# Squares of a decoder layer summed on VectorE before one TensorE product, a first shift in two parts, and last residual sums shared with GpSimd

## The chip, the cores and the metric

One Trainium2 chip, one program on 8 cores. Each core computes one prompt sequence of 2048 tokens and 16 of the 128 sample tokens, and no core waits for another. The metric is the device time of the slowest core, in microseconds (us).

## The reference

A layer of a hybrid decoder: feed-forward, mixer, feed-forward, each between two normalizations and steered by a condition `c`.

```python
def rms_norm(x, w):
    y = x32 * lax.rsqrt(jnp.mean(x32 * x32, axis=-1, keepdims=True) + EPS)
    return y * w
def swiglu(h, w_gate, w_up, w_down):
    return (silu(h @ w_gate) * (h @ w_up)) @ w_down
mod = (silu(c) @ w_ada + b_ada).reshape(B, 9, 1, 1024)   # shift, scale, gate for each of three parts
x += 0.5 * g1 * rms_norm(swiglu(modulate(rms_norm(x, pre1), sh1, sc1), ...), post1)
x += gm * rms_norm([RG-LRU | HGRN2](modulate(rms_norm(x, preM), shm, scm) @ w_in) @ w_out, postM)
x += 0.5 * g2 * rms_norm(swiglu(modulate(rms_norm(x, pre2), sh2, sc2), ...), post2)
```

Widths: 1024 model, 2816 feed-forward. Features lie on the partitions, so the mean of squares in `rms_norm` is a sum over 128 partitions and over 8 chunks of 128 features.

## The kernel before

All orders are written out by hand, one instruction stream for each engine, with semaphores between them. Tokens are treated in four blocks of 512, `x` being one tile of 8 chunks by 2048 tokens. A feed-forward (`fi` 0 or 1) has two passes (`half`), each over two blocks; the pass number is `p = 2*fi + half`, 0 to 3. Between passes 1 and 2 lies the mixer (`tensor_prompt` and its partners).

A pass has a gate and up part, and then a down part. In the first, each of 22 pieces `j` of the feed-forward width gives for each of two blocks `bi` eight gate products (L661) and eight up products (L672); ScalarE takes the silu into `sg` (L839), and VectorE multiplies it into `actT` (L983). In the down part TensorE computes 16 groups, numbered `g`, one for each output chunk `dc` and block `bi`, of 22 products each (L705), into the banks pb5 and pb6 in turn. `down_groups` gives their order: the two blocks alternate, but in pass 3 from group 10 on come first the last chunks of block 0 and then those of block 1.

After each group ScalarE copies the bank to `yv` (L857) and squares it into one of four tiles `sq` in bfloat16 (`scalar_square`, L489). In groups 0 to 7 of the passes 0 to 2 it also squares one chunk of `x` of each of the next two blocks. TensorE sums each square with one product by a matrix of 1/1024 (`tensor_squares`, L476): one stream of eight squares for each of two blocks of y (banks pb4 and pb7), and one for each of two blocks of x (pb0 and pb1).

From group 9 on, while the remaining groups run, the next pass's input is made: ScalarE turns the sums of x into `rstd` by Ln and Exp (`scalar_rstd`, L505 and L507). For 16 chunks VectorE multiplies (`vector_scaled`, through `vector_tmp`, L549) into one of two tiles `tmp`, and ScalarE adds the shift (`scalar_shift`, L514), three chunks in each group. In the program of VectorE nothing stands between these 16 chunks in passes 0 and 1. The y streams become `rstd` after the pass (`scalar_half_end`), and the residual of y (L549 and L579) is added during the next pass, or early in the mixer.

The first pass has no pass before it. `tensor_ffn` starts with products of the conditions' weights, `w_ada` (L432): eight pieces for the scale, then eight for the shift, each followed by one square of block 0 or 1. ScalarE then adds 16 shifts (`scalar_first_h`, L534), all of them behind the eighth shift piece and behind the second block's `rstd`. Weights come in by GpSimd's queue into a ring of ten tiles, `x` by SyncE's.

At the end, VectorE adds the residual of the last two blocks (L549, L579, eight chunks each), with the sample tokens' end (L1075) between them, and SyncE stores.

## Time and profile before

| | |
|---|---|
| median of 3 runs | 1450.17 us (1449.55 to 1450.39) |
| the profiled execution: time, span | 1450.51 us, 1449.5 us |
| spans of the eight cores | 1446.2 to 1449.5 us |
| TensorE busy | 1317.3 us, 91% of the span |
| VectorE, ScalarE busy | 619.5 us, 628.9 us |
| GpSimd busy, all of it issues of transfers but four small fills | 255.6 us |

Busy times overlap. A matmul's duration in the rows holds its way through the array; how fast they follow each other is read from starts. "Idle before" is how long the engine had stood still, and behind the arrow stands what ended that. Passes 0 to 3 have their down parts at about 224 to 311, 472 to 554, 1091 to 1183 and 1338 to 1428 us of the span.

### The profile page before, as it was taken

How to read it: one execution, taken by the hardware profiler on the slowest of the kernel's cores; microseconds unless marked ns; L12 is line 12 of the kernel's file. 1: busy time of each engine (PE TensorE's matmuls, PEld its weight loads, DVE VectorE, ACT ScalarE, POOL GpSimd, SP SyncE). 2: the span in 40 equal slices, each digit the busy share in tenths (PEclk: the TensorE clock that was granted, in tenths of full speed). 3: DMA queues.
4: the chain of work that ended last, by engine and by line, in shares of the span. 5: the costliest groups of instructions: out<-in, count | busy, mean ns of one | idle time of the engine just before them, and what ended most of it. 6: DMA issues, size and time to landing. Idle time of an engine off the chain costs nothing.

```text
span 1449.5 us, 24969 instructions; the slowest of 8 cores (1446.2 to 1449.5 us)
## 1 busy us (share of the span) xinstructions
PE 1317.3 (91%) x8353; PEld 628.9 (43%) x8353; DVE 619.5 (43%) x1148; ACT 628.9 (43%) x1071; POOL 255.6 (18%) x487
## 2 busy tenths in 40 slices
PE   1799999999999997877998986899999999999994
PEld 0345444444444443433444443344444444444441
DVE  1312120035422026997777888576630045422006
ACT  3511113461121357787987887742232461111222
...
DMA packets 97852, 151.68 MB, mean 105 GB/s; under 512 B 10176, under 2 KB 32192, under 8 KB 97728
## 3 DMA queue, kind: packets, MB, share of 16 engines
...
q14 instruction: 52, 0.43, 0.1%
...
## 4 chain that ended last, share of the span: by engine, by line
PE 74%; DVE 11%; issue 7%; ACT 3%; DMA 3%; DVEq 1%; POOL 0%; ACTq 0%; POOLq 0%
PE pb L661 21%; PE pb L672 21%; PE pb L705 20%; PE pb L1550 3%; DMA ring<-w_ada 3%; PE pb L1596 2%; DVE regC L2183 2%; PE pb L476 2%; DVE tmp L549 1%; DVE regC L2258 1%; PE pb L432 1%; DVE sg L2106 1%; PE pb L1573 1%; DVE regC L2227 1%; DVE tmp L2089 1%
## 5 line engine op out<-in xcount | busy, mean ns | idle before, releaser
L661 PE MATMUL pb<-regA,ring 128*128 128x512 bf16 x1408 | 335.1, 380 | 2.9 <-ACT regA L534 2.3
L672 PE MATMUL pb<-regA,ring 128*128 128x512 bf16 x1408 | 334.3, 380 | 0.0
L705 PE MATMUL pb<-regC,ring 128*128 128x512 bf16 x1408 | 314.1, 379 | 1.2 <-DVE modpart L450 1.2
L983 DVE TENSOR_TENSOR regC<-sg,pb 128x512 bf16<-128x512 f32 x176 | 121.0, 687 | 403.0 <-PE pb L672 365.6
L839 ACT ACTIVATE sg<-pb 128x512 f32<-128x512 f32 x176 | 104.9, 597 | 411.6 <-PE pb L661 408.4
L672 PEld LDWEIGHTS pb<-regA,ring 128*128 128x128 bf16 x1408 | 138.2, 98 | 167.1 <-issue 2.0
L705 PEld LDWEIGHTS pb<-regC,ring 128*128 128x128 bf16 x1408 | 137.0, 98 | 164.5 <-issue 1.2
L661 PEld LDWEIGHTS pb<-regA,ring 128*128 128x128 bf16 x1408 | 129.5, 97 | 148.8 <-issue 7.8
L1550 PE MATMUL pb<-regA,ring 128*128 128x512 bf16 x640 | 164.6, 404 | 0.0
L857 ACT ACTIVATE regB<-pb 128x512 f32<-128x512 f32 x64 | 38.2, 597 | 203.1 <-PE pb L705 203.0
L549 DVE SCALAR_TENSOR_TENSOR tmp<-xT_sb,Acoef,rstd 128x512 f32<-128x512 f32 x48 | 34.5, 750 | 173.1 <-ACT rstd L507 134.7
L402 POOL DMA_DIRECT2D ring<-w_down x96 | 50.8, 537 | 279.7 <-PE pb L705 183.1
L1550 PEld LDWEIGHTS pb<-regA,ring 128*128 128x128 bf16 x640 | 60.7, 102 | 71.4 <-issue 16.5
L402 POOL DMA_DIRECT2D ring<-w_in x96 | 50.7, 530 | 227.0 <-PE pb L1550 149.4
L402 POOL DMA_DIRECT2D ring<-w_gate x88 | 46.8, 532 | 236.1 <-PE pb L661 192.7
L402 POOL DMA_DIRECT2D ring<-w_up x88 | 46.9, 533 | 167.3 <-PE pb L661 78.9
L1596 PE MATMUL pb<-regB,ring 128*128 128x512 bf16 x256 | 63.0, 392 | 11.1 <-ACT regC L1936 7.9
L402 POOL DMA_DIRECT2D ring<-w_ada x72 | 38.1, 539 | 128.0 <-PE pb L661 66.2
L476 PE MATMUL pb<-sq,ones_d 128*128 128x512 bf16 x128 | 43.9, 404 | 13.6 <-ACT sq L489 13.6
L549 DVE SCALAR_TENSOR_TENSOR tmp<-regB,Gcoef,rstd 128x512 f32<-128x512 f32 x64 | 47.7, 746 | 10.7 <-ACT rstd L507 10.7
L2183 DVE SCALAR_TENSOR_TENSOR regC<-regC,pb 128x128 f32<-128x128 f32 x128 | 44.2, 345 | 10.4 <-DVE regC L2183 0.5
L579 DVE TENSOR_TENSOR xT_sb<-xT_sb,tmp 128x512 f32<-128x512 f32 x64 | 44.3, 692 | 6.7
...
## 6 DMA issues: line engine op xcount, KB each, us to landing
...
```

Source lines behind the costliest of these rows:

```text
L402: pool.dma_start(out=k.ring[i % NR][:, 0:n, :], in_=src).then_inc(k.ld_ring[i % NR], 16)
L476: pe.matmul(bank[:, :], k.ones_d[:], k.sq[i % 4][:], start=(c == 0), stop=(c == 7)).then_inc(k.pe_sq, 1)
L549: dve.scalar_tensor_tensor(k.tmp[i % 2][:], in0, col, k.rstd[r % len(k.rstd)][:], ALU.mult, ALU.mult).then_inc(k.dve_tmp, 1)
L579: dve.tensor_tensor(k.x[:, c, cols], k.x[:, c, cols], k.tmp[i % 2][:], ALU.add).then_inc(k.dve_x, 1)
L661: mm = pe.matmul(pg[:], wg[:, c, :], k.hT[bi][:, c, :], start=(c == 0), stop=(c == 7))
L672: mm = pe.matmul(pu[:], wu[:, c, :], k.hT[bi][:, c, :], start=(c == 0), stop=(c == 7))
L705: mm = pe.matmul(py[:], wd[dc][j // 8][:, j % 8, :], k.actT[bi][:, j, :], start=(j == 0), stop=(j == NJ - 1))
L839: act.activation(out=k.sg[n % 2][:], in_=k.pb[n % 2][:], func=AF.Silu).then_inc(k.act_silu, 1)
L983: dve.tensor_tensor(k.actT[bi][:, j, :], k.sg[n % 2][:], k.pb[2 + n % 2][:], ALU.mult).then_inc(k.dve_act, 1)
L1550: mm = pe.matmul(k.pb[bank][:], w[:, c, :], h[:, c, :], start=(c == 0), stop=(c == 7))
L1596: mm = pe.matmul(bank[:], w[:, c, :], k.mixT[B % 2][:, c, :], start=(c == 0), stop=(c == 7))
L2183: dve.scalar_tensor_tensor(u.St[:, c, :] if c < 7 else S[:], u.St[:, c - 1, :] if c else S[:], u.A8[:, c:c + 1], k.bD[:, c % 4 * 128:c % 4 ...
```

## The change

- In the down parts TensorE no longer sums each square. VectorE adds the squares of a stream in float32 (`vector_y_square`, `vector_x_square`; the sums lie in `sg` and `tmp`), the last addition goes to bfloat16, and TensorE makes one product for each stream (`tensor_x_mean`, `tensor_y_mean`), in pass 3 two for each y stream, the second for the chunk that comes last.
- VectorE's additions stand group by group in its program, and the three `vector_scaled` of a group now stand behind the addition of that group (`vector_next_half`).
- At the start, the shift of the first part is taken in two halves (`vector_first_shift`, banks pb6 and pb7). ScalarE adds the first four shifts ahead of the second block's `rstd`. TensorE's sums of the second block move back and come in pairs, and 18 dummy products (`tensor_warm`) stand between them.
- At the end, 7 of the 16 last residual additions go to GpSimd (`POOL_X`), with results of VectorE's multiplications in `yv`.

```diff
@@ def scalar_first_norm
     if blk == 0:
         scalar_s1_rs(k, 0, k.pb[4][:, 0:NS])
+    else:
+        scalar_first_h(k, range(4))
     scalar_rstd(k, k.pb[blk], summed)
...
+def vector_first_shift(k, part):
+    dve, o = k.nc.vector, 4 * part
+    dve.wait_ge(k.pe_ada, 8 + 4 * (part + 1))
+    dve.tensor_tensor(k.shT[:, o:o + 4, :], ...).then_inc(k.dve_mod if part else k.dve_sh, 1)
...
+POOL_X = ((0, 2, 4, 6), (0, 2, 4))
+def gpsimd_last_x(k):
+    for bi in range(2):
+        cols = slice((2 + bi) * 512, (3 + bi) * 512)
+        for c in POOL_X[bi]:
+            pool.wait_ge(k.dve_tmp, LAST_TMP + 8 * bi + c + 1)
+            pool.tensor_tensor(k.x[:, c, cols], k.x[:, c, cols], k.yv[bi][:, c, :], ALU.add).then_inc(k.pool_x, 1)
...
+def vector_last_residual(k, bi, c):
+    dve.scalar_tensor_tensor(y, y, k.G[2][:, c, 0:1], k.rstd[bi][:], ALU.mult, ALU.mult).then_inc(k.dve_tmp, 1)
+    if c not in POOL_X[bi]:
+        dve.wait_ge(k.dve_tmp, i + 1)
+        dve.tensor_tensor(k.x[:, c, cols], k.x[:, c, cols], y, ALU.add).then_inc(k.dve_x, 1)
...
@@ def tensor_ffn, the start
         for c in range(8):
             tensor_ada(k, 1, c)
-            tensor_squares(k, k.pb[1], c, None)
+            if c >= 3:
+                for i in range(2 * (c - 3), min(8, 2 * (c - 2))):
+                    tensor_squares(k, k.pb[1], i, None)
+                tensor_warm(k, 3 if c < 7 else 6)
@@ def tensor_ffn, the gate and up part
                 if j == 0 and bi == 0 and half == 1:
-                    tensor_down_square(k, fi, 0, 15)
+                    tensor_y_mean(k, p - 1, 1)
@@ def tensor_ffn, the down part
+            else:
+                pe.wait_ge(k.act_ysq, 16 * p + g - 1)
             for j in range(NJ):
...
-            if g:
-                tensor_down_square(k, fi, half, g - 1)
-                if p < 3 and g <= 8:
-                    for b in range(2):
-                        tensor_squares(k, k.pb[b], g - 1, (k.act_silu, 44 * (p + 1)))
+            if p < 3 and g == 8:
+                for b in range(2):
+                    tensor_x_mean(k, p, b)
+            if g and groups[g - 1] == (7, 0):
+                tensor_y_mean(k, p, 0)
...
+def vector_y_square(k, p, bi, dc):
+    last = 6 if p == 3 else 7
+    if not 1 <= dc <= last:
+        return
+    dve.wait_ge(k.act_ysq, 16 * p + y_group(p, bi, dc) + 1)
+    if dc >= 2:
+        dve.wait_ge(k.dve_ysq, y_added(p, bi, dc - 1))
+    acc, sq = stream_acc(k, bi), k.sq[bi]
+    dve.tensor_tensor((sq if dc == last else acc)[:], acc[:], sq[:], ALU.add).then_inc(k.dve_ysq, 1)
...
+def tensor_y_mean(k, p, bi):
+    pe.wait_ge(k.dve_ysq, y_added(p, bi, last))
+    mm = pe.matmul(bank[:], k.ones_d[:], k.sq[bi][:], start=True, stop=(p < 3))
...
@@ def vector_ffn
-        vector_first_scaled(k, 0)
-        vector_ada(k, 1)
+        vector_first_scaled(k, 0, range(8))
+        vector_first_shift(k, 0)
+        vector_first_scaled(k, 1, range(2))
+        vector_first_shift(k, 1)
+        vector_first_scaled(k, 1, range(2, 8))
         dve.wait_ge(k.dve_mod, 2)
         vector_s1(k, 0)
-        vector_first_scaled(k, 1)
...
+        for g, (dc, bi) in enumerate(down_groups(p)):
+            vector_y_square(k, p, bi, dc)
+            if p < 3:
+                vector_next_half(k, fi, half, g)
+            if p == 3 and g == 13:
+                vector_s2(k, 2, k.pe_sdn, 16)
+                vector_last_block(k, 0)
...
+def vector_next_half(k, fi, half, g):
+    if g < 8:
+        for b in range(2):
+            vector_x_square(k, p, b, g)
+    elif p == 2 and g == 8:
+        vector_s2(k, 1, k.pe_wo, 8)
+    elif g >= 10:
+        for i in range(3 * (g - 10), min(16, 3 * (g - 9))):
+            vector_scaled(k, ln, b0 + i // 8, i % 8)
```

TensorE in the down part of pass 0, from the end of group 8 (pb5, of which the sample tokens' products L767 are last) over group 9 (pb6). Before, with a sum for a chunk of y in pb7 and for two of x:

```order
L767 MATMUL pb3<-actsT,ring8 128x16 x6
L476 MATMUL pb7<-sq1,ones_d 128x512
L476 MATMUL pb0<-sq2,ones_d 128x512
L476 MATMUL pb1<-sq3,ones_d 128x512
L705 MATMUL pb6<-regC,ring6 128x512 x8
L705 MATMUL pb6<-regC,ring7 128x512 x8
L705 MATMUL pb6<-regC,ring8 128x512 x6
L476 MATMUL pb4<-sq0,ones_d 128x512
```

Of the changed kernel, where L771 are the down products, L838 the sample tokens' and L939 the sums of x:

```order
L838 MATMUL pb3<-actsT,ring8 128x16 x6
L939 MATMUL pb0<-sq2,ones_d 128x512
L939 MATMUL pb1<-sq3,ones_d 128x512
L771 MATMUL pb6<-regC,ring6 128x512 x8
L771 MATMUL pb6<-regC,ring7 128x512 x8
L771 MATMUL pb6<-regC,ring8 128x512 x6
L771 MATMUL pb5<-regC,ring9 128x512 x8
```

Three sums a group are gone here, and two products stand where the last of them were.

VectorE in the down part of pass 1, over the chunks 3 to 8 of the next input. Before:

```order
L549 SCALAR_TENSOR_TENSOR tmp1<-xT_sb,Acoef1,rstd0 128x512
L549 SCALAR_TENSOR_TENSOR tmp0<-xT_sb,Acoef1,rstd0 128x512
L549 SCALAR_TENSOR_TENSOR tmp1<-xT_sb,Acoef1,rstd0 128x512
L549 SCALAR_TENSOR_TENSOR tmp0<-xT_sb,Acoef1,rstd0 128x512
L549 SCALAR_TENSOR_TENSOR tmp1<-xT_sb,Acoef1,rstd0 128x512
L549 SCALAR_TENSOR_TENSOR tmp0<-xT_sb,Acoef1,rstd1 128x512
```

Of the changed kernel, from group 11 on: L559 is the same multiplication, and L920 adds a square of y to the sum of its stream.

```order
L920 TENSOR_TENSOR sg1<-sg1,sq1 128x512
L559 SCALAR_TENSOR_TENSOR tmp1<-xT_sb,Acoef1,rstd0 128x512
L559 SCALAR_TENSOR_TENSOR tmp0<-xT_sb,Acoef1,rstd0 128x512
L559 SCALAR_TENSOR_TENSOR tmp1<-xT_sb,Acoef1,rstd0 128x512
L920 TENSOR_TENSOR sg0<-sg0,sq0 128x512
L559 SCALAR_TENSOR_TENSOR tmp0<-xT_sb,Acoef1,rstd0 128x512
L559 SCALAR_TENSOR_TENSOR tmp1<-xT_sb,Acoef1,rstd0 128x512
L559 SCALAR_TENSOR_TENSOR tmp0<-xT_sb,Acoef1,rstd1 128x512
```

Each three multiplications now stand behind an addition that waits for ScalarE's square of the group.

VectorE between the last two blocks' residuals. Before, from the end of block 0:

```order
L1075 TENSOR_TENSOR smt<-smt,rs 128x128
L1077 TENSOR_TENSOR smt<-smt,Gcoef2 128x128
L1079 TENSOR_TENSOR xsT_sb<-xsT_sb,smt 128x128
L549 SCALAR_TENSOR_TENSOR tmp0<-regB,Gcoef2,rstd1 128x512
L579 TENSOR_TENSOR xT_sb<-xT_sb,tmp0 128x512
L549 SCALAR_TENSOR_TENSOR tmp1<-regB,Gcoef2,rstd1 128x512
L579 TENSOR_TENSOR xT_sb<-xT_sb,tmp1 128x512
L549 SCALAR_TENSOR_TENSOR tmp0<-regB,Gcoef2,rstd1 128x512
L579 TENSOR_TENSOR xT_sb<-xT_sb,tmp0 128x512
L549 SCALAR_TENSOR_TENSOR tmp1<-regB,Gcoef2,rstd1 128x512
```

Of the changed kernel, where L616 is the multiplication, L620 the addition, and L1250 to L1254 the sample tokens' end:

```order
L1250 TENSOR_TENSOR smt<-smt,rs 128x128
L1252 TENSOR_TENSOR smt<-smt,Gcoef2 128x128
L1254 TENSOR_TENSOR xsT_sb<-xsT_sb,smt 128x128
L920 TENSOR_TENSOR sq1<-sg1,sq1 128x512
L616 SCALAR_TENSOR_TENSOR regB<-regB,Gcoef2,rstd1 128x512 x2
L620 TENSOR_TENSOR xT_sb<-xT_sb,regB 128x512
L616 SCALAR_TENSOR_TENSOR regB<-regB,Gcoef2,rstd1 128x512 x2
L620 TENSOR_TENSOR xT_sb<-xT_sb,regB 128x512
L616 SCALAR_TENSOR_TENSOR regB<-regB,Gcoef2,rstd1 128x512 x2
L620 TENSOR_TENSOR xT_sb<-xT_sb,regB 128x512
```

The addition for the second-last chunk of block 1 (L920) has moved behind the whole residual of block 0. The additions of the chunks 0, 2 and 4 of block 1 (4 chunks in block 0) stand in GpSimd's program, at its end.

## Rows read from the trace of the kernel before

**Rows 1.** The page's chain that ended last, by line.

```profile
PE pb L661 21%; PE pb L672 21%; PE pb L705 20%; PE pb L1550 3%; DMA ring<-w_ada 3%; PE pb L1596 2%; DVE regC L2183 2%; PE pb L476 2%; DVE tmp L549 1%; DVE regC L2258 1%; PE pb L432 1%; DVE sg L2106 1%; PE pb L1573 1%; DVE regC L2227 1%; DVE tmp L2089 1%
```

**Rows 2.** The page's costliest groups: busy us, mean ns | idle before, releaser.

```profile
L705 PE MATMUL pb<-regC,ring 128*128 128x512 bf16 x1408 | 314.1, 379 | 1.2 <-DVE modpart L450 1.2
...
L476 PE MATMUL pb<-sq,ones_d 128*128 128x512 bf16 x128 | 43.9, 404 | 13.6 <-ACT sq L489 13.6
```

**Rows 3.** Busy times by stretch, pass 0's down part (columns as named).

```profile
core 7: us, PE busy (x) PEld busy (x) DVE busy (x) ACT busy (x) POOL busy (x), PEclk, DMA share, GB/s
...
217.00:311.00 94.00, 92.83 (x608) 44.79 (x607) 14.25 (x24) 39.40 (x69) 12.71 (x24) 1.00 0.45 69
```

**Rows 4.** Timeline, TensorE, pass 0 after group 1: start, us, what.

```profile
233.92 0.81 PE L476 MATMUL pb<-sq,ones_d 128*128 128x512 bf16 x3
234.57 4.91 PE L705 MATMUL pb<-regC,ring 128*128 128x512 bf16 x22
```

**Rows 5.** Timeline of the start, TensorE and ScalarE.

```profile
49.11 0.37 PE L432 MATMUL pb<-siluT,ring 128*128 128x17 bf16 x8 [1.50 <-DMA ring<-w_ada]
...
51.32 9.89 ACT L534 ACTIVATE regA<-regB,shiftT 128x512 bf16<-128x512 f32 x16
...
52.17 4.88 PE L661 MATMUL pb<-regA,ring 128*128 128x512 bf16 x8 [2.26 <-ACT regA L534]
...
56.84 3.62 PE L672 MATMUL pb<-regA,ring 128*128 128x512 bf16 x8
...
60.72 1.46 PE L661 MATMUL pb<-regA,ring 128*128 128x512 bf16 x6
```

**Rows 6.** Timeline of group 14, pass 1, ScalarE and VectorE.

```profile
544.28 0.60 ACT L857 ACTIVATE regB<-pb 128x512 f32<-128x512 f32 x1 [1.60 <-PE pb L705]
544.78 0.59 ACT L489 ACTIVATE sq<-pb 128x512 bf16<-128x512 f32 x1
545.25 1.33 ACT L514 ACTIVATE regA<-tmp,shiftT 128x512 bf16<-128x512 f32 x2
546.08 1.42 DVE L549 SCALAR_TENSOR_TENSOR tmp<-xT_sb,Acoef,rstd 128x512 f32<-128x512 f32 x2 [2.54 <-ACT regA L514]
546.92 0.72 ACT L514 ACTIVATE regA<-tmp,shiftT 128x512 bf16<-128x512 f32 x1 [0.34 <-DVE tmp L549]
547.75 0.75 DVE L549 SCALAR_TENSOR_TENSOR tmp<-xT_sb,Acoef,rstd 128x512 f32<-128x512 f32 x1 [0.26 <-ACT regA L514]
```

**Rows 7.** Timeline from pass 1 into the mixer.

```profile
553.95 0.38 PE L476 MATMUL pb<-sq,ones_d 128*128 128x512 bf16 x1
...
555.79 0.69 ACT L505 ACTIVATE rstd<-pb,eps_col 128x512 f32<-128x512 f32 x1
...
561.07 1.10 PE L1514 MATMUL pb<-sq,ones_d 128*128 128x512 bf16 x2 [4.80 <-ACT sq L1778]
```

**Rows 8.** Timeline from pass 0 into pass 1.

```profile
310.76 0.38 PE L476 MATMUL pb<-sq,ones_d 128*128 128x512 bf16 x1
...
313.00 1.28 ACT L839 ACT_TABLE_LOAD   x1 [0.29 <-PE pb L661]
...
319.60 0.56 PE L432 MATMUL pb<-siluT,ring 128*128 128x17 bf16 x14 [1.14 <-ACT rs L917]
```

**Rows 9.** Timeline from pass 2 into pass 3.

```profile
1181.31 0.26 ACT L908 ACTIVATE rs<-pb,eps_col 128x16 f32<-128x16 f32 x1
...
1182.74 0.38 PE L476 MATMUL pb<-sq,ones_d 128*128 128x512 bf16 x1
...
1186.63 0.35 PE L754 MATMUL pb<-hsT,ring 128*128 128x16 bf16 x8
```

**Rows 10.** Timeline of the end, TensorE and VectorE.

```profile
1417.50 0.38 PE L476 MATMUL pb<-sq,ones_d 128*128 128x512 bf16 x1
...
1421.74 0.75 DVE L549 SCALAR_TENSOR_TENSOR tmp<-regB,Gcoef,rstd 128x512 f32<-128x512 f32 x1 [8.19 <-ACT rstd L507]
...
1434.44 0.75 DVE L549 SCALAR_TENSOR_TENSOR tmp<-regB,Gcoef,rstd 128x512 f32<-128x512 f32 x1
...
1445.51 0.69 DVE L579 TENSOR_TENSOR xT_sb<-xT_sb,tmp 128x512 f32<-128x512 f32 x1
```

More of the change, by code:

```diff
@@ L202 @@
 NSS = 6
[L203 removed]
+F1_NORM = 10
 class Carve:
@@ L524, in scalar_first_norm, with scalar_first_h @@
         scalar_s1_rs(k, 0, k.pb[4][:, 0:NS])
+    else:
+        scalar_first_h(k, range(4))
     scalar_rstd(k, k.pb[blk], summed)
-def scalar_first_h(k):
+def scalar_first_h(k, chunks):
     act = k.nc.scalar
-    act.wait_ge(k.dve_mod, 2)
-    for i in range(16):
+    for i in chunks:
+        if i == 0:
+            act.wait_ge(k.dve_sh, 1)
+        elif i == 4:
+            act.wait_ge(k.dve_mod, 2)
         act.wait_ge(k.dve_tmp, i + 1)
@@ L558, in vector_scaled, with vector_first_scaled @@
     vector_tmp(k, k.x[:, c, blk * 512:(blk + 1) * 512], k.A[l][:, c, 0:1], (k.act_h, k.n_dve.h))
-def vector_first_scaled(k, blk):
+def vector_first_shift(k, part):
+    dve, o = k.nc.vector, 4 * part
+    dve.wait_ge(k.pe_ada, 8 + 4 * (part + 1))
+    dve.tensor_tensor(k.shT[:, o:o + 4, :], k.pb[6 + part][:, 17 * o:17 * (o + 4)].rearrange("p (g t) -> p g t", t=17),
+                      k.cst[:, C_BADA + o:C_BADA + o + 4, None].broadcast_to([128, 4, 17]),
+                      ALU.add).then_inc(k.dve_mod if part else k.dve_sh, 1)
+    k.n_dve.ada += part
+def vector_first_scaled(k, blk, chunks):
     dve = k.nc.vector
     dve.wait_ge(k.act_rstd, blk + 1)
-    for c in range(8):
+    for c in chunks:
         k.n_dve.h += 1
@@ L691, in tensor_ffn @@
         wd = {}
-        for g, (dc, bi) in enumerate(down_groups(p)):
+        groups = down_groups(p)
+        for g, (dc, bi) in enumerate(groups):
             if bi == 0:
@@ L725, in tensor_ffn, with tensor_warm @@
     if fi == 1:
-        tensor_down_square(k, 1, 1, 15)
+        tensor_y_mean(k, 3, 1)
+def tensor_warm(k, n):
+    for i in range(n):
+        k.nc.tensor.matmul(k.pb[3][:], k.ones_d[:], k.resets[:], start=True, stop=True)
 def tensor_h_ready(k, p, bi):
@@ new lines, in y_added, with stream_acc, scalar_y_square @@
+def y_added(p, bi, dc):
+    last = 6 if p == 3 else 7
+    return 14 * p + len([d for d, b in down_groups(p)[:y_group(p, bi, dc) + 1] if 1 <= d <= last])
+def stream_acc(k, s):
+    return k.sg[s] if s < 2 else k.tmp[s - 2]
+def scalar_y_square(k, p, bi, dc, src):
+    act = k.nc.scalar
+    if dc == 0:
+        out = stream_acc(k, bi)
+    elif p == 3 and dc == 7:
+        out = k.sq[bi + 2]
+    else:
+        out = k.sq[bi]
+        if dc >= 2:
+            act.wait_ge(k.dve_ysq, y_added(p, bi, dc - 1))
+        elif p == 2:
+            act.wait_ge(k.m["stx"], 32)
+    act.activation(out=out[:], in_=src, func=AF.Square).then_inc(k.act_ysq, 1)
@@ new lines, in scalar_x_square @@
+def scalar_x_square(k, p, b, c, src):
+    act = k.nc.scalar
+    if c >= 2:
+        act.wait_ge(k.dve_xsq, 14 * p + 2 * (c - 2) + b + 1)
+    elif c == 1 and p == 2:
+        act.wait_ge(k.m["stw"], 32)
+    act.activation(out=(k.sq[2 + b] if c else stream_acc(k, 2 + b))[:], in_=src, func=AF.Square).then_inc(k.act_xsq, 1)
+def vector_y_square(k, p, bi, dc):
+    dve = k.nc.vector
+    last = 6 if p == 3 else 7
+    if not 1 <= dc <= last:
+        return
+    dve.wait_ge(k.act_ysq, 16 * p + y_group(p, bi, dc) + 1)
+    if dc >= 2:
+        dve.wait_ge(k.dve_ysq, y_added(p, bi, dc - 1))
+    acc, sq = stream_acc(k, bi), k.sq[bi]
+    dve.tensor_tensor((sq if dc == last else acc)[:], acc[:], sq[:], ALU.add).then_inc(k.dve_ysq, 1)
@@ new lines, in tensor_y_mean @@
+def tensor_y_mean(k, p, bi):
+    pe, fi = k.nc.tensor, p // 2
+    if p == 0:
+        pe.wait_ge(k.dve_sgu, NJ)
+    elif p == 1:
+        pe.wait_ge(k.act_s1, 5)
+    elif p == 2:
+        pe.wait_ge(*k.sa.after("rso"))
+        pe.wait_ge(*k.sd.after("osb"))
+        pe.wait_ge(k.m["postL"], 4)
+    if p % 2:
+        pe.wait_ge(k.act_ln, (5, 13)[fi] + bi)
+    bank = k.pb[4] if bi == 0 else k.pb[7]
+    last = 6 if p == 3 else 7
+    pe.wait_ge(k.dve_ysq, y_added(p, bi, last))
+    mm = pe.matmul(bank[:], k.ones_d[:], k.sq[bi][:], start=True, stop=(p < 3))
+    if p == 3:
+        pe.wait_ge(k.act_ysq, 16 * p + y_group(p, bi, 7) + 1)
+        mm = pe.matmul(bank[:], k.ones_d[:], k.sq[bi + 2][:], start=False, stop=True)
+    mm.then_inc(k.pe_mean, 1)
```

137 lines of the change are left out of this document (79 added, 58 removed).

## The prediction, made before the changed kernel was run

> **What bounds the kernel now.** I read the chain that ended last first: three lines of TensorE, the gate, up and down products, hold 62% of the span [rows 1]. The groups by line then say that these products hardly wait: 1.2 us of idle time before 1408 down products [rows 2]. So in the four passes the count of instructions on TensorE is the time, and one product fewer is worth the distance between two starts. The sums of squares are part of that count: 128 products, 43.9 us busy [rows 2]. The busy times by stretch show what could take them over: VectorE works 14.3 us and ScalarE 39.4 us of the 94 us around pass 0's down part [rows 3]. Last I read timelines at five places where TensorE does not set the pace, or hands it over: the start, the three ends of passes, and the tail.
>
> **Sums off TensorE.** A sum costs 0.217 us: three starts take 234.57 - 233.92 = 0.65 us [rows 4]. Before, there are 16 at the start and 32, 32, 32 and 16 in the passes. After, 16 at the start and 4 in each pass, 32 in all. So 96 go: 96 x 0.217 = 20.8 us less. The additions that take their place are 28 in each of passes 0 to 2 and 12 in pass 3; at the 0.69 us of VectorE's addition of this size [rows 10] that is 19.3 us a pass, beside 14.3 us of work in 94 us [rows 3]. By amount they are hidden. Their place in the order is another matter.
>
> **Ends of the passes.** From group 10 on VectorE makes the next pass's input, three chunks a group. Before, two of a group's three multiplications were done before ScalarE came to them: copy at 544.28, square 0.50 later, first shift at 545.25, 0.97 behind the copy. VectorE refilled both tiles at 546.08 and 547.75 for the third shift and the next group [rows 6]. Now the multiplications of a group stand behind an addition that waits for that group's square. Counted from the copy's start: square ends at 1.09; addition at 1.2; first multiplication at 1.8 (0.69 less an overlap as in the pairs, 0.08), ends 2.55; first shift 2.65 to 3.37; third multiplication 3.47 to 4.22, since its tile comes free with the first shift; third shift 4.32; next copy 4.95 (durations and the 0.1 us of each handing over from rows 6). TensorE's group takes 4.75 (the row of 22 products, 4.91, less the 0.16 by which a product outlasts the next start) [rows 4, 6]. So the loop of ScalarE and VectorE is 0.2 us longer than a group, and it is now what ends last. TensorE itself doesn't feel it, for it only waits for the square of two groups ago. The next stage does.
> - Into pass 1: the sample tokens' products give TensorE about 0.5 us more in every second group, so nothing piles up. The last shift starts 2.65 instead of 0.97 behind its copy, 1.7 later; the table load behind it at 313.00 had waited 0.3 for TensorE [rows 8], so 1.3 to 1.4 remain. The same chain on ScalarE leads to the wait of 1.14 us at 319.60, where TensorE is already late. Cost 1.3.
> - Into the mixer: five loops of 0.2 make 1.0, plus 1.7 for the last shift: 2.7. ScalarE's Ln at 555.79 starts the chain that ends TensorE's 4.80 us of idle time at 561.07 [rows 7], so all of it shows. Cost 2.7; that wait becomes about 7.5.
> - Into pass 3: again 1.0 and 1.7, and small pieces for the sample tokens (as L908, 0.26) lie in ScalarE's part of the loop [rows 9], four of them or five, about 1.2. The last shift ends some 5.9 behind the end of group 15 and the sample's input 6.1 behind, where the sample's products began 3.9 behind (1186.63 - 1182.74) [rows 9]. Cost 2.3.
>
> Together 6.3 us are given back. The bounds are 0, if VectorE makes up the order by slack that I do not see, and 9, if each hand-over costs twice 0.1.
>
> **The start.** The eighth shift piece is there at 49.11, brought by the queue of weights; the change moves no load ahead of it, so I leave that time. Before, 16 shifts of 9.89/16 = 0.62 us begin at 51.32; the second block's gate products start at 60.72 and need 8 x 0.216 = 1.7 [rows 5]: end 62.4. Now four shifts lie ahead. But the rest waits for the second half of the shift, which VectorE computes behind the second block's `rstd` and two multiplications. TensorE's pairs of sums reach that `rstd` only with the seventh piece, near 47, so Ln, Exp (1.3), two multiplications (1.4) and the sum (0.3) bring the fifth shift to about 51.9. Twelve shifts later it is 59.3, and the gate products end at 59.5. Gain 2.9. TensorE ran at its lower level here, 1.2 GHz: the first up products are spaced 3.62 less the overlap over 8, about 0.43 us, after a stretch in which it had stood waiting between products [rows 5]. The dummies fill such gaps; if the spacing falls to 0.216 the up products gain 1.7, but these lie under ScalarE's shifts. The dummies behind the last piece, six of 0.22 to 0.43, end before the fifth shift. If the clock falls again while TensorE waits for shifts, 1.7 of the gain is lost. I take 2.5, bounds 0.5 and 5.
>
> **The tail.** From the end of group 13 at 1417.50 to block 0's first multiplication nothing changes. Block 0 and the sample tokens took 12.70 us, block 1 from 1434.44 to 1446.20, 11.76 [rows 10]: 1.46 a pair, and 0.67 for a multiplication with none behind it (1.42 less 0.75 [rows 6]). Moving an addition saves 0.79. Block 0 gets 3.2 shorter. But then comes the addition for the second-last square, which the order holds behind block 0; behind it TensorE's two products, Ln and Exp: 0.7 + 1.1 + 1.7. Block 1 starts about 0.4 later than before. It then has five pairs and three lone ones, 9.3 instead of 11.7. Gain 2.0, with GpSimd's additions hidden beside: they have 2.1 us for each pair of chunks. No row has GpSimd adding. The nearest is VectorE's 0.69, and from below and above I take once and twice that, 0.7 to 1.4; either fits into 2.1.
>
> **Sum.** -20.8 + 6.3 - 2.5 - 2.0 = -19.0 us. The profiled execution took 1450.5, so 1431.5; the median of the runs is 0.3 lower, which I leave aside.
>
> **Rivals.**
> *VectorE and GpSimd take turns.* Both read `yv` and `x` in the last blocks. If only one can read at a time, each of GpSimd's seven additions stops VectorE for its length: 7 x 0.7 to 7 x 1.4 = 4.9 to 9.7 us on the chain that ends the kernel, so 1436 to 1441, middle 1438.5. For it: VectorE's operations leave small gaps behind each awaited multiplication in which the other can begin. Against it: no row shows it, as the two never compute together here. The Trainium skill, "SBUF — State Buffer", section "Who interferes with whom", has this rule: a VectorE instruction with two SBUF inputs and a GpSimd instruction that reads SBUF lock each other out for the whole instruction. By that page the exchange of the last additions costs time. "GPSIMD Engine Reference" of the Trainium skill, section "When to use GPSIMD", calls two-input operations about twice as slow there as on VectorE; by the two the tail would be near the upper end. Neither sentence is needed for the sum.
> *The ends of the passes cost nothing.* If the chain behind a pass does not begin with the last shift, 6.3 us come back: 1425. For it: before, VectorE idles 2.54 us in a group [rows 6]. Against: the new waits stand in a row, and idle time is used only by what may run then.
> *Not faster.* The loop above grows past the slack that TensorE has on it. TensorE waits for the square of two groups ago, which forgives about 3.4 us a pass; beyond that each of the six late groups of three passes costs the loop's excess over 4.75. To lose 19 us the loop would have to be 6.3 us: (19/3 + 3.4)/6 = 1.6 over. My count is 4.95. It decides only if every hand-over costs about 0.3 instead of 0.1, and would give 1451.
> *The start gains nothing, and the ends of passes cost their 9*: 1436 to 1437.
>
> **Chances.** The forecast, 1427 to 1435: 0.55. Taking turns, 1436 to 1441: 0.22. Free ends of passes, 1422 to 1427: 0.13. No gain at the start and dear ends: 0.06. Not faster: 0.04, half of it within 0.2% (2.9 us, about what a measurement of this kernel can tell from no change). The range of 8 in 10 runs from 1424 to 1441. Faster by over 0.2%: 0.96, within: 0.02, slower: 0.02.
>
> **What the profile after would show.** Sums of squares in the down parts gone, down groups 4.75 apart but for the sample tokens' products. Between group 9 and 15 the copy lagging a little more behind each group, about 1 us at group 15 of pass 1; TensorE's wait early in the mixer at 7 to 8 us instead of 4.80. The second block's first gate products ending near 59.5. In the tail, VectorE's multiplications 0.67 apart where no addition follows; gaps of a GpSimd addition's length there would show turns taken. What would make it wrong: the additions on VectorE longer than 0.69 us with one input in bfloat16, or squares waiting for them from group 0 on, which would show as ScalarE idle behind VectorE.

## The result and the profile after

The changed kernel takes **1443.17 us** (median; 1442.12 to 1443.64) against 1450.17 (1449.55 to 1451.14): ratio 0.9949, 95% interval 0.9936 to 0.9962. (One of its five executions ran disturbed, at a lower clock on half of the cores, and counts only in this median; the table further down leaves such executions out, while some expectations quote medians with them: 1443.2, 1433.3, 1429.5, 1445.6.) That is 7.0 us less, where 19.0 were forecast, and above the stated range of 1424 to 1441. The profiled execution took 1442.46 us; its slowest core is core 6 with a span of 1441.4, and the others reach from 1435.1.

First the page of the changed kernel: the engines' busy times, the down products, and VectorE's additions of squares.

```profile
PE 1300.3 (90%) x8275; PEld 621.8 (43%) x8275; DVE 682.3 (47%) x1238; ACT 630.8 (44%) x1071; POOL 268.0 (19%) x494
L771 PE MATMUL pb<-regC,ring 128*128 128x512 bf16 x1408 | 310.4, 380 | 1.4 <-DVE modpart L458 1.2
L920 DVE TENSOR_TENSOR sg<-sg,sq 128x512 f32<-128x512 f32 x46 | 31.9, 692 | 166.8 <-ACT sq L897 166.8
```

An addition takes 0.692 us, as forecast. The 1408 down products wait for 1.4 us in all (1.2 before [rows 2]); this line alone shows no loss. Where the time went is read by following places of the program through both profiles (us of the span; before core 7, after core 6). By the same trace the down parts of passes 2 and 3 began before the change at 1098 and 1344, and not at the 1091 and 1338 given with the profile before.

| place | before | after | difference |
|---|---|---|---|
| pass 0, first down product | 223.87 | 222.63 | -1.24 |
| pass 0, end of the down part | 310.76 | 303.48 | -7.28 |
| pass 1, first down product | 471.50 | 466.96 | -4.54 |
| pass 1, end of the down part | 553.95 | 543.36 | -10.59 |
| mixer, end of TensorE's long early wait | 561.07 | 553.63 | -7.44 |
| pass 2, first down product | 1098.28 | 1089.18 | -9.10 |
| pass 2, end of the down part | 1182.74 | 1171.87 | -10.87 |
| pass 3, first down product | 1344.00 | 1334.16 | -9.84 |
| pass 3, end of group 13 | 1417.50 | 1405.28 | -12.22 |
| end of the span | 1449.5 | 1441.4 | -8.1 |

The down parts of passes 0 and 1 each give their 6.0 us (28 sums). But 2.7 us are lost between passes 0 and 1, 3.2 into the mixer, 4.3 inside pass 2, another 1.0 into pass 3, and 4.1 in the tail; the mixer gives 1.7 back.

**The loop of the late groups.** The timeline of ScalarE and VectorE in the changed kernel, one group of pass 1 (start, duration, engine; in brackets the idle time and what ended it) answers to [rows 6]:

```profile
535.09 0.58 ACT L1014 ACTIVATE regB<-pb 128x512 f32<-128x512 f32 x1
535.57 0.59 ACT L897 ACTIVATE sq<-pb 128x512 bf16<-128x512 f32 x1
536.33 0.69 DVE L920 TENSOR_TENSOR sg<-sg,sq 128x512 f32<-128x512 f32 x1 [1.96 <-ACT sq L897]
536.94 1.41 DVE L559 SCALAR_TENSOR_TENSOR tmp<-xT_sb,Acoef,rstd 128x512 f32<-128x512 f32 x2
537.78 1.39 ACT L519 ACTIVATE regA<-tmp,shiftT 128x512 bf16<-128x512 f32 x2 [1.62 <-DVE tmp L559]
538.60 0.75 DVE L559 SCALAR_TENSOR_TENSOR tmp<-xT_sb,Acoef,rstd 128x512 f32<-128x512 f32 x1 [0.26 <-ACT regA L519]
539.45 0.72 ACT L519 ACTIVATE regA<-tmp,shiftT 128x512 bf16<-128x512 f32 x1 [0.28 <-DVE tmp L559]
540.08 0.57 ACT L1014 ACTIVATE regB<-pb 128x512 f32<-128x512 f32 x1
```

The loop, from one copy to the next, is 540.08 - 535.09 = 4.99 us (forecast 4.95), the first shift is 2.69 behind its copy (2.65). And the copy no longer waits for TensorE: this loop is now longer than TensorE's group of 4.75. Its price on TensorE stands at four places of its timeline:

```profile
313.50 0.55 PE L440 MATMUL pb<-siluT,ring 128*128 128x17 bf16 x16 [2.32 <-ACT rs L1074]
313.97 2.73 PE L725 MATMUL pb<-regA,ring 128*128 128x512 bf16 x8
547.13 0.38 PE L959 MATMUL pb<-sq,ones_d 128*128 128x512 bf16 x1 [1.67 <-DVE sq L920]
553.63 1.10 PE L1689 MATMUL pb<-sq,ones_d 128*128 128x512 bf16 x2 [6.12 <-ACT sq L1953]
1160.12 0.34 PE L851 MATMUL pb<-sqs,ones_d 128*128 128x16 bf16 x8 [2.05 <-ACT sqs L1059]
1160.69 11.34 PE L771 MATMUL pb<-regC,ring 128*128 128x512 bf16 x44 [0.22 <-issue]
1176.69 0.35 PE L825 MATMUL pb<-hsT,ring 128*128 128x16 bf16 x8 [0.78 <-DVE hsT L1232]
```

The wait behind pass 0 was 1.14 [rows 8] and is 2.32. At the mixer 4.80 [rows 7] became 6.12, with 1.67 more ahead of it. The wait of 2.05 inside pass 2 is new: TensorE's mean for the sample tokens stands behind group 13 and needs a square that ScalarE's loop brings late. Behind 313.50 and 1160.12 the products are spaced wider than 0.216 us: 44 of them take 11.34 where elsewhere they take 9.66. The stretches (us; busy times of the engines, then the granted clock in the third last column):

```profile
308.00:313.90 5.90, 3.58 (x31) 1.70 (x29) 0.69 (x1) 5.57 (x10) 1.06 (x2) 1.00 0.95 146
313.90:319.10 5.20, 5.20 (x23) 2.02 (x20) 0.69 (x1) 2.15 (x3) 1.06 (x2) 0.67 0.86 134
1160.60:1166.00 5.40, 5.31 (x17) 2.12 (x18) 2.77 (x4) 2.45 (x4) 0.00 (x0) 0.68 0.95 140
```

Granted clocks of 0.67 and 0.68 over these stretches are a mixture of the two levels, 1.2 and 2.4 GHz. TensorE had stood still for 2.32 and 2.05 us just before. The second stretch is there on all eight cores, the first on six; cores 0 and 2 have the same wait of 2.32 us and no slow products behind it.

**The tail.** Behind the end of group 13 (1405.28), block 0 on VectorE and GpSimd, then what starts block 1, and VectorE's last addition; it answers to [rows 10]:

```profile
1409.44 1.41 DVE L616 SCALAR_TENSOR_TENSOR regB<-regB,Gcoef,rstd 128x512 f32<-128x512 f32 x2 [1.29 <-ACT rstd L512]
1410.35 1.64 POOL L604 TENSOR_TENSOR xT_sb<-xT_sb,regB 128x512 f32<-128x512 f32 x1 [24.17 <-DVE regB L616]
1410.96 1.57 DVE L620 TENSOR_TENSOR xT_sb<-xT_sb,regB 128x512 f32<-128x512 f32 x1
1412.46 1.40 DVE L616 SCALAR_TENSOR_TENSOR regB<-regB,Gcoef,rstd 128x512 f32<-128x512 f32 x2
...
1422.44 0.69 DVE L920 TENSOR_TENSOR sq<-sg,sq 128x512 bf16<-128x512 f32 x1
1423.27 0.59 PE L959 MATMUL pb<-sq,ones_d 128*128 128x512 bf16 x1 [7.70 <-DVE sq L920]
1425.95 1.42 DVE L616 SCALAR_TENSOR_TENSOR regB<-regB,Gcoef,rstd 128x512 f32<-128x512 f32 x2 [2.82 <-ACT rstd L512]
1437.24 0.69 DVE L620 TENSOR_TENSOR xT_sb<-xT_sb,regB 128x512 f32<-128x512 f32 x1
```

A pair of chunks takes 1412.46 - 1409.44 = 3.02 us, no less than two times the old 1.46. VectorE's addition beside GpSimd's is recorded with 1.57 us instead of 0.69. Block 1 starts 20.67 us behind the end of group 13; before it was 1434.44 - 1417.50 = 16.94.

### The profile page after: what moved, and what is told of

It reads as the page before. It is cut to its first block, busy times and chain, and to the rows that moved or that the text cites. A ratio compares the mean times of both kernels' runs of the same rounds, so it can differ in the third digit from the quotient of the medians.

```text
span 1441.4 us, 25024 instructions; the slowest of 8 cores (1435.1 to 1441.4 us)
## 1 busy us (share of the span) xinstructions
PE 1300.3 (90%) x8275; PEld 621.8 (43%) x8275; DVE 682.3 (47%) x1238; ACT 630.8 (44%) x1071; POOL 268.0 (19%) x494
## 4 chain that ended last, share of the span: by engine, by line
PE 68%; DVE 13%; issue 9%; ACT 6%; DMA 3%; DVEq 1%; ACTq 0%; SPq 0%; POOLq 0%
PE pb L725 21%; PE pb L736 21%; PE pb L771 15%; PE pb L1725 3%; DVE tmp L559 2%; DVE regC L2360 2%; PE pb L1771 2%; DMA xT_sb<-xT 1%; DMA ring<-w_ada 1%; DVE regC L2435 1%; ACT regA L519 1%; PE pb L440 1%; ACT sq L897 1%; DVE regC L2404 1%; DVE regB L616 1%
## 5 line engine op out<-in xcount | busy, mean ns | idle before, releaser
L771 PE MATMUL pb<-regC,ring 128*128 128x512 bf16 x1408 | 310.4, 380 | 1.4 <-DVE modpart L458 1.2
L771 PEld LDWEIGHTS pb<-regC,ring 128*128 128x128 bf16 x1408 | 136.3, 98 | 163.7 <-issue 4.2
L920 DVE TENSOR_TENSOR sg<-sg,sq 128x512 f32<-128x512 f32 x46 | 31.9, 692 | 166.8 <-ACT sq L897 166.8
L440 PE MATMUL pb<-siluT,ring 128*128 128x17 bf16 x576 | 23.0, 172 | 31.1 <-DMA ring<-w_ada 28.7
L519 ACT ACTIVATE regA<-tmp,shiftT 128x512 bf16<-128x512 f32 x48 | 33.8, 722 | 33.7 <-DVE tmp L559 33.7
L1771 PEld LDWEIGHTS pb<-regB,ring 128*128 128x128 bf16 x256 | 23.5, 98 | 42.2 <-issue 18.6
```

The source lines that it names most:

```text
L440: mm = pe.matmul(k.pb[bank][:, o:o + 17], w[:, c, :], k.siluT[:, c, :], start=(c == 0), stop=(c == 7))
L519: act.activation(out=hT[:, c, :], in_=k.tmp[i % 2][:], func=AF.Identity, bias=k.shT[:, 8 * l + c, 0:1]).then_inc(k.act_h, 1)
L771: mm = pe.matmul(py[:], wd[dc][j // 8][:, j % 8, :], k.actT[bi][:, j, :], start=(j == 0), stop=(j == NJ - 1))
L1771: mm = pe.matmul(bank[:], w[:, c, :], k.mixT[B % 2][:, c, :], start=(c == 0), stop=(c == 7))
```

## The experiments

Twelve kernels, in three groups that each ran on one chip beside the kernel before. As the cores spread by 2 to 9 us and only the slowest sets the time, the last column gives the mean over all eight cores and the same executions, less that of the kernel before in the same group (1447.4, 1447.2, 1446.7); for the changed kernel it is 1439.1 less 1447.1, the mean of these three. Even this mean differs by 0.2 to 1.2 us (standard deviation) between executions of one kernel, and most rows rest on three to six executions: differences of under about 1 us between two rows are not told apart from scatter.

| kernel | ratio, 95% interval | median us | mean of cores, less before |
|---|---|---|---|
| the changed kernel | 0.9949 (0.9936 to 0.9962) | 1442.8 | -8.0 |
| mult_first | 0.9875 (0.9855 to 0.9895) | 1432.0 | -19.9 |
| y_early | 0.9934 (0.9920 to 0.9947) | 1440.4 | -10.7 |
| s1_late | 0.9948 (0.9934 to 0.9962) | 1442.5 | -8.6 |
| no_pool | 0.9947 (0.9932 to 0.9962) | 1442.3 | -8.6 |
| best | 0.9851 (0.9837 to 0.9865) | 1428.6 | -22.4 |
| fill | 0.9921 (0.9908 to 0.9934) | 1438.6 | -11.3 |
| pool_alone | 0.9988 (0.9979 to 0.9997) | 1448.4 | -2.3 |
| old_head | 0.9963 (0.9949 to 0.9977) | 1444.3 | -6.5 |
| no_warm | 0.9958 (0.9944 to 0.9971) | 1443.8 | -7.6 |
| squares_best | 0.9858 (0.9844 to 0.9873) | 1429.3 | -20.3 |
| best_no_pool | 0.9855 (0.9838 to 0.9871) | 1428.5 | -22.5 |
| best_fill | 0.9835 (0.9820 to 0.9849) | 1425.3 | -23.9 |

**mult_first: order or amount?**

```diff
+            if p < 3 and g >= 10:
+                vector_next_half(k, fi, half, g, 0)      # the group's first two multiplications
             vector_y_square(k, p, bi, dc)
             if p < 3:
-                vector_next_half(k, fi, half, g)
+                vector_next_half(k, fi, half, g, 1)      # the third
```

> The changed kernel, with the order on VectorE changed in groups 10 to 15 of passes 0 to 2: two of the group's three multiplications stand ahead of the addition of squares, as they stood before ahead of nothing, and the third behind it; the count of instructions is the same on every engine. Theory A (the places that the additions have in the order make the ends of the passes dear): the loop of copy, square and shifts is again shorter than TensorE's group (copies 4.75 apart instead of 4.98), the first shift starts 1.0 behind its copy instead of 2.65; TensorE's wait at the mixer falls from 6.12 to about 4.8, that behind pass 0 from 2.32 to about 1.1, the wait of 2.05 in pass 2 is gone, and with them the stretches at a granted clock of 0.67 behind two of these waits (1.7 us each): together 1.3 + 1.2 + 2.05 + 2 x 1.7 = 8, so 1433 to 1437 us. Theory B (the amount of VectorE's work makes them dear, or the falls of the clock have nothing to do with the waits): -2 to 0, 1441 to 1443.

Theory A: the order costs 11.9 us by the mean of the cores, more than the 8 expected and near the 11.3 that the four losses of the table make (2.7 + 3.2 + 4.3 + 1.0, rounded). The same group in this kernel (core 4), ScalarE and VectorE:

```profile
535.34 0.60 ACT L1014 ACTIVATE regB<-pb 128x512 f32<-128x512 f32 x1 [1.32 <-PE pb L771]
536.31 1.33 ACT L519 ACTIVATE regA<-tmp,shiftT 128x512 bf16<-128x512 f32 x2
536.59 0.69 DVE L920 TENSOR_TENSOR sq<-sg,sq 128x512 bf16<-128x512 f32 x1 [1.72 <-ACT sq L897]
540.09 0.60 ACT L1014 ACTIVATE regB<-pb 128x512 f32<-128x512 f32 x1 [1.32 <-PE pb L771]
```

The copy waits 1.32 us for TensorE again, and copies are 4.75 apart. TensorE's timeline at the same places:

```profile
311.50 0.55 PE L440 MATMUL pb<-siluT,ring 128*128 128x17 bf16 x16 [0.92 <-ACT rs L1074]
312.12 1.89 PE L725 MATMUL pb<-regA,ring 128*128 128x512 bf16 x8
546.95 1.10 PE L1691 MATMUL pb<-sq,ones_d 128*128 128x512 bf16 x2 [4.39 <-ACT sq L1955]
1154.31 9.66 PE L771 MATMUL pb<-regC,ring 128*128 128x512 bf16 x44
```

The waits are 0.92 and 4.39, the one inside pass 2 is gone, and eight products take 1.89 and 44 take 9.66 us again. From pass 2's first down product to pass 3's the changed kernel takes 245.0 us on each core and this one 239.6 to 240.3, against 245.7 before: on five cores (239.7) the 28 sums at 0.217 us (6.1) arrive whole, on the other three 5.4 to 5.7.

**s1_late: does the lower clock follow the wait?**

```diff
-            if p == 2 and g == 13:
+            if p == 2 and g == 14:
                 tensor_s1(k, 2, k.pb[2][:, NS:2 * NS])
```

> The changed kernel, with TensorE's products for the sample tokens' mean of squares in pass 2 one group later (behind group 14 instead of 13); nothing else. In the changed kernel TensorE waits 2.05 us there for ScalarE's square of the sample tokens, and its 44 products behind that wait take 11.34 instead of 9.66 us at a granted clock of 0.68. Theory A (the wait brings the slower stretch): both go, 2.05 + 1.68 = 3.7 us, and about 1 us of it comes back at pass 3's start, where the last shift and the sample tokens' input are now waited for longer: -2 to -3.5 us, 1440 to 1441. Theory B (the slower stretch comes in any case, and the wait only moves to pass 3's start): -0.5 to +0.5.

Only 0.6 us, which is within the scatter. The wait of 2.05 is gone, but three others stand behind the pass, and the wide spacing has moved behind them (TensorE, core 7):

```profile
1163.67 4.91 PE L771 MATMUL pb<-regC,ring 128*128 128x512 bf16 x22
1171.09 1.89 PE L736 MATMUL pb<-regA,ring 128*128 128x512 bf16 x8 [0.58 <-ACT rs L1065]
1173.24 0.38 PE L959 MATMUL pb<-sq,ones_d 128*128 128x512 bf16 x1 [0.26 <-DVE sq L920]
1175.00 0.35 PE L825 MATMUL pb<-hsT,ring 128*128 128x16 bf16 x8 [1.39 <-DVE hsT L1232]
1175.41 2.97 PE L725 MATMUL pb<-regA,ring 128*128 128x512 bf16 x8
```

Theory B, in size and in kind. Here the lag of ScalarE's loop was paid at the next instructions that needed it; the later place only postponed it.

**fill: the wait without the standing still.**

```diff
                 if g == 40:
+                    pe.wait_ge(k.act_ysq, 16)
+                    tensor_fill(k, 6, 10)       # ten dummy products into the free bank 6
                     pe.wait_ge(k.act_s2, 1)
...
             if p == 2 and g == 13:
+                pe.wait_ge(k.dve_s2, 6)
+                tensor_fill(k, 3, 9)
                 tensor_s1(k, 2, k.pb[2][:, NS:2 * NS])
```

> The changed kernel, with dummy products on TensorE inside its two waits that are followed by a lower clock: ten of 128x512 ahead of the first modulation piece of pass 1 (wait of 2.32 us on ScalarE's sample scale), and nine ahead of the sample tokens' mean in pass 2's down part (wait of 2.05 us on ScalarE's square). They take 2.2 and 1.9 us; what ends the waits stays. Theory A (the granted clock falls because TensorE stood still): both stretches at 0.67 of the clock are gone, 1.66 + 1.68 = 3.3 us, 1440 us; where the dummies end behind what was waited for, up to 0.5 less. Theory B (the clock falls for another reason, as what the other engines do): the falls stay, +0 to +0.5 us, 1443 to 1443.7.

3.3 us less by the mean of the cores, as theory A had it. On all eight cores the products behind both waits are at 0.216 us again. The clock of the two stretches, now 1.00 (core 3):

```profile
311.50:317.00 5.50, 5.27 (x39) 2.47 (x37) 0.69 (x1) 3.65 (x7) 1.10 (x3) 1.00 0.92 133
1158.30:1164.00 5.70, 5.62 (x27) 2.58 (x28) 2.77 (x4) 3.03 (x6) 0.00 (x0) 1.00 0.92 130
```

So each of these two waits, 2.05 and 2.32 us, cost about 1.7 us again behind it, and that part comes from TensorE's standing still. The Trainium skill, "TensorE: Matmul & The Clock Gate", Part 1, says that the gate of the clock follows how busy TensorE has been; the changed kernel and fill agree.

**no_pool and pool_alone: what GpSimd's additions do.**

```diff
-POOL_X = ((0, 2, 4, 6), (0, 2, 4))
+POOL_X = ((), ())                          # no_pool
...
+    if c in POOL_X[bi]:                    # pool_alone, in vector_last_residual
+        dve.wait_ge(k.pool_x, 4 * bi + POOL_X[bi].index(c) + 1)
```

> The changed kernel with no addition on GpSimd: VectorE makes all 16 residual additions of the last two blocks, as before the change; all else stays. In the changed kernel's profile a pair of chunks of the last block takes 3.0 us (GpSimd's addition 1.64 us, VectorE's addition beside it 1.57 us); VectorE alone took 1.46 us a chunk. Theory A (GpSimd and VectorE shut each other out for a whole addition, so the exchange gives nothing): 7 additions of 1.64 us go, VectorE gets 7 of 0.79 us and its own nine fall from up to 1.57 to 0.75 us; 8 chunks take 11.7 instead of 12.0 us, and the kernel takes 1443 +- 1 us. Theory B (the forecast's: GpSimd's additions lie beside VectorE's work and only the place of the eighth square's addition costs): VectorE gets 7 x 0.79 = 5.5 us more on the chain, 1448 to 1449 us.

> The changed kernel, with VectorE waiting in the last two blocks, behind each of the seven chunks that GpSimd adds, until that addition has ended; all else stays. In the changed kernel GpSimd's addition is recorded with 1.64 us beside a multiplication of VectorE's, and VectorE's next addition with 1.57. Theory A (they take turns, and the records hold the time in which one waits for the other): alone, GpSimd's addition is recorded with about 1.1 us (1.64 less the 0.5 for which the multiplication still ran) and VectorE's with 0.69; a pair of chunks takes 0.75 + 0.1 + 1.1 + 0.1 + 0.75 + 0.1 + 0.69 = 3.6 less what the hand-overs overlap, against 3.0, so +0 to +3 us. Theory B (they run side by side, and each is slowed by the other): GpSimd's addition alone takes 0.8 us or so, and a pair 3.2. Theory C (GpSimd's addition takes 1.64 by itself): a pair takes 4.2 us, +7 us, 1450.

Without GpSimd the kernel takes the same time (0.6 us less by the mean, within the scatter), as theory A of no_pool had it. Alone, with VectorE waiting, GpSimd's addition is recorded with 1.26 us (pool_alone, core 3):

```profile
1409.90 0.75 DVE L616 SCALAR_TENSOR_TENSOR regB<-regB,Gcoef,rstd 128x512 f32<-128x512 f32 x1 [1.29 <-ACT rstd L512]
1410.80 1.26 POOL L604 TENSOR_TENSOR xT_sb<-xT_sb,regB 128x512 f32<-128x512 f32 x1 [24.17 <-DVE regB L616]
1412.16 0.75 DVE L616 SCALAR_TENSOR_TENSOR regB<-regB,Gcoef,rstd 128x512 f32<-128x512 f32 x1 [1.52 <-POOL xT_sb L604]
1413.02 0.69 DVE L622 TENSOR_TENSOR xT_sb<-xT_sb,regB 128x512 f32<-128x512 f32 x1
1413.63 0.75 DVE L616 SCALAR_TENSOR_TENSOR regB<-regB,Gcoef,rstd 128x512 f32<-128x512 f32 x1
```

In the changed kernel GpSimd's 1410.35 to 1411.99 overlaps VectorE's multiplication (to 1410.85) by 0.50 us and its addition (from 1410.96) by 1.03: 1.53 together. The two additions are 0.38 and 0.88 longer than alone: 1.26 of the 1.53 us were lost. So they nearly take turns; a pair is 3.0 us side by side, 3.7 one after the other (7 x 0.7 = 5, measured 5.7), and 2.9 with VectorE alone. That is theory A of pool_alone in kind; in size it had 1.1 us for the addition, at most 3.6 for a pair and 3 for the kernel. The exclusion that the Trainium skill states in "SBUF — State Buffer", "Who interferes with whom", for a VectorE instruction with two SBUF inputs beside a GpSimd instruction that reads SBUF, is borne out by 1.26 of the 1.53 us; and 1.26 against 0.69 is 1.8 times, near the factor of two of "GPSIMD Engine Reference", "When to use GPSIMD".

**y_early: the addition that stood behind block 0.**

```diff
+            if (p, g) != (3, 14):
                 vector_y_square(k, p, bi, dc)
...
         vector_last_residual(k, bi, c)
+        if bi == 0 and c == 1:
+            vector_y_square(k, 3, 1, 6)
```

> The changed kernel, with VectorE's addition of the second-last square of the last pass moved from behind block 0's eight chunks to behind its second chunk; all else stays. In the changed kernel block 1 starts 20.67 us behind the end of group 13, before the change 16.94. Theory A (the wait of TensorE's two sums on this addition, 7.70 us, and Ln and Exp behind it, lie on the end's chain): block 1 starts as soon as block 0 and the sample tokens' pieces are through, 3.5 us earlier or a little less (the addition itself delays block 0 by 0.7), so -2.5 to -3.5 us against the changed kernel, about 1440. Theory B (block 1 waits for the sample tokens' own chain or for the last group's square, which would keep it where it is): -0.5 to 0, 1443.

2.7 us less, theory A. The addition and block 1's start (core 7; block 0 starts at 1410.47):

```profile
1413.49 0.68 DVE L920 TENSOR_TENSOR sq<-sg,sq 128x512 bf16<-128x512 f32 x1
1423.87 0.29 DVE L1257 TENSOR_TENSOR xsT_sb<-xsT_sb,smt 128x128 f32<-128x128 f32 x1
1424.08 1.41 DVE L616 SCALAR_TENSOR_TENSOR regB<-regB,Gcoef,rstd 128x512 f32<-128x512 f32 x2
```

Block 1 now follows the sample tokens' last piece at once, 13.61 us behind block 0's start instead of 16.51.

**old_head and no_warm: the start.** old_head takes back the start whole; the lines are those of the diff ahead, and no_warm only takes out the dummies.

```diff
-                tensor_warm(k, 3 if c < 7 else 6)     # no_warm
```

> The changed kernel with its start as it was before the change: the shift in one part, the eight sums of the second block each behind a piece of the shift, the second block's input behind the whole shift, no dummy products; all else stays. Theory A (the step gives what the two profiles show, the first down product 1.24 us earlier): slower than the changed kernel by 1 to 1.5 us, 1444.2 to 1444.7. Theory B (the forecast's 2.5 us, of which one late piece of weights hid a part in the profiled run): 1445.5 to 1446. Theory C (what is gained at the start is lost at a later wait): 1443 +- 0.3.

> The changed kernel without the 18 dummy products of the start; all else of it stays. With the old start whole (old_head) the kernel took 1445.6 us, with the new one 1443.2. Theory A (the dummies keep the granted clock up while TensorE waits for pieces and for weights, and the first up products then take 1.9 instead of 3.6 us, but these lie under ScalarE's shifts, as the forecast has it): 0 to +0.4 us, 1443.2 to 1443.6. Theory B (a share of the start's gain is the clock's, for the up products stand ahead of the second block's gate products): +0.5 to +1.7 us, 1444 to 1445.

The start is worth 1.5 us here and 2.2 between squares_best and best_no_pool below; the dummies 0.4, which is within the scatter. In no_warm the first gate products are at the wide spacing again, behind a wait for weights (core 7; below it the same place in best):

```profile
53.03 3.57 PE L724 MATMUL pb<-regA,ring 128*128 128x512 bf16 x8 [3.91 <-DMA ring<-w_up]
```

```profile
52.53 1.47 PE L725 MATMUL pb<-regA,ring 128*128 128x512 bf16 x6 [2.26 <-DMA ring<-w_up]
```

But the dummies (L797) also take TensorE's time ahead of this. In the changed kernel's profile, three of them and the seventh shift piece:

```profile
46.30 1.49 PE L797 MATMUL pb<-resets,ones_d 128*128 128x512 bf16 x3
49.29 0.35 PE L440 MATMUL pb<-siluT,ring 128*128 128x17 bf16 x8
```

Three dummies take 1.49 us there, and 0.81 from 48.64 on, when they are at 2.4 GHz. By the mean of the eight cores the seventh piece starts at 47.9 with the dummies and at 46.7 without, and pass 0's first down product at 221.4 and 221.1. So the faster products behind them bought no earlier down part.

**best, squares_best, best_no_pool, best_fill: do the parts add up?** best is mult_first and y_early together. best_no_pool is best with no addition on GpSimd, squares_best that with the old start too, and best_fill is best with dummies in the mixer's wait:

```diff
             tensor_y_mean(k, 1, 1)
+            tensor_fill(k, 1, 20)
```

> The two edits that helped, together: in groups 10 to 15 of passes 0 to 2 two multiplications ahead of the addition of squares (alone 1433.3 against 1443.2 us), and in the last pass the second-last square's addition behind the second chunk of block 0 (alone 1440.4). Theory A (one edit's gain lies in the passes, the other's in the tail, and they have nothing in common): 1433.3 - 2.8 = 1430.5, 1429.5 to 1431.5 us. Theory B (the slowest of eight cores sets the time, and the cores spread by 7.5 us in the run of the first edit, so the second shows only in part): 1431.5 to 1433.

> The squares' change alone, with both better orders: the start as before the change, no addition on GpSimd. Theory A (the forecast's term of -20.8 us for 96 products on TensorE holds, the ends of the passes cost nothing in this order, and the addition of the last pass's second-last square costs VectorE 0.7 in the tail): 1450.2 - 20.8 + 0.7 = 1430.1 us. By the runs so far it is 1429.5 plus the start's 2.4, 1431.9. Theory B (the gain of the squares is smaller than counted, and the better orders win something else): 1433 or more.

> The version with both better orders (1429.5 us), with no addition on GpSimd. By the timelines eight chunks take 11.7 us on VectorE alone and 12.0 with GpSimd's four additions between. Theory A (the exchange gives nothing, in this order neither): 1429 to 1430 us. Theory B (with block 1 starting right behind block 0 VectorE is busy throughout the tail, and an exchange that saves anything shows here): +1 us or more.

> The version with both better orders (1429.5 us), with 20 dummy products of 128x512 on TensorE inside its wait of 4.39 us early in the mixer. Behind that wait the next nine products take twice their time, about 1.9 us more, and later waits there are for VectorE (0.91, 0.67 and 2.63 us). Theory A (TensorE is on the chain there): the stretch at the lower clock goes, -1 to -1.9 us, 1427.6 to 1428.5. Theory B (what follows is ended by VectorE's and ScalarE's chain, which the products at the lower clock do not feed in time to matter): the waits grow by what the products save, 0 +- 0.4 us.

The gains add up: 8.0 + 11.9 + 2.7 = 22.6, best 22.4. The squares alone in the good order give 20.3, where the forecast's own term less the addition in the tail gives 20.8 - 0.7 = 20.1. GpSimd gives nothing in this order either. best_fill has the lowest median, with a ratio of 0.9835 against 0.9949 of the changed kernel; its interval overlaps that of best. It gains 1.5 us over best by the mean of the cores, near theory A's most, and 3.3 by the median, more than either theory had (TensorE, core 2):

```profile
546.73 1.89 PE L1737 MATMUL pb<-regA,ring 128*128 128x512 bf16 x8
555.91 0.38 PE L1816 MATMUL pb<-kc_sb,regC 128*128 128x128 bf16 x4 [2.05 <-DVE regC L2323]
557.90 3.40 PE L1737 MATMUL pb<-regA,ring 128*128 128x512 bf16 x8
```

The products behind the filled wait are fast, as theory A said; but VectorE is then waited for 2.05 instead of 0.91 us, as B said, and the lower clock comes there. At pass 2's first down product the mean over the cores of this profile is 1080.1, that of best's 1080.2, and both spans are 1424.3 by that mean. So these profiles show no gain, and neither its size nor its place is shown.

## Why the prediction was wrong

**Right in mechanism and size.** The term of 96 sums, 20.8 us (squares_best: 20.3, with 0.7 of it paid in the tail). Right too were the addition of 0.69 us, the loop of 4.95 (4.99), the first shift 2.65 behind its copy (2.69), and that the ends of the passes would pay for it.

**Ends of the passes, +6.3 forecast, 11.9 measured: the first step that failed.** The sentence "TensorE itself doesn't feel it, for it only waits for the square of two groups ago" looked at one of TensorE's waits only. Its mean for the sample tokens in pass 2 waits for the square that ScalarE is making just then, and cost 2.05: from pass 2's first down product to pass 3's, 5.3 us went where 2.3 were forecast (by the two times named for it, 6.1 and 3.9, even 2.2). At the wait behind pass 0, "TensorE is already late" was right and the wait itself well priced (1.3 forecast, 1.2 more measured), but not what the granted clock does behind such waits: 1.66 more there and 1.68 in pass 2, 3.3 in all by fill. I had weighed such a fall at the start only. At the mixer TensorE waited 1.67 + 6.12 = 7.8 us, within "7 to 8"; the step from the end of the pass to the end of that wait lost 3.15, not 2.7. The rival of free ends is refuted for this order; in the order of mult_first the ends cost next to nothing.

**The tail, -2.0 forecast, +4.1 by the two profiles: the second.** The exchange was counted at 7 x 0.79 = 5.5 us of gain; it gives nothing. That is the rival "VectorE and GpSimd take turns", and it is shown; its own price of 4.9 to 9.7 us fits (5.5 is what went missing). The sign that it named, gaps of a GpSimd addition's length, did not come: taking turns shows as longer records, 1.57 us for 0.69. I gave it 0.22, as no row spoke for it, although the rule of the Trainium skill, "SBUF — State Buffer", "Who interferes with whom", which the prediction names, did; these runs bear the rule out. "Block 1 starts about 0.4 later than before" rested on the shorter block 0; without it 3.6 were left by the same count, and 3.7 came. y_early takes 2.7 of them back.

**The start, -2.5 forecast, 1.5 and 2.2 measured.** Within its bounds. The fifth shift was forecast at 51.9 and is at 52.14 in best, where the second block's last gate product starts at 59.74 (59.5 forecast). The 51.9 is near, but as far as its text shows by luck: the terms named for it, 47 + 1.3 + 1.4 + 0.3, give 50.0. In best 1.6 us more pass from the seventh shift piece at 47.33 to Ln at 48.95, for the two sums and for ScalarE's four shifts, which end at 49.04. In the changed kernel's profile both are 1.3 later, at 53.40 and 61.00: TensorE comes to the seventh piece only at 49.29 (before 46.81). It did not wait for weights there: from the fourth piece at 42.85 on it is busy with sums and dummies, the first six dummies at the lower level. The prediction let the dummies fill gaps at no cost.

Sum of the misses: 5.6 + 6.1 + 0.6 = 12.3 where 11.0 (by the mean of the cores) to 12.0 are missing. The difference may lie in the mixer: from the end of TensorE's long wait to pass 2's first down product it is 1.6 us shorter by the mean of the cores, 536.0 before and 534.4 after, but it differs by 3 to 6.5 us between cores of one run. What sets that isn't settled.

No case of the prediction held alone: taking turns gave 1438.5, and the dearer ends of the passes bring it to 1444, near the 1443.2 measured.
